# Attention's product with the values: values stationary, two query tiles moving at once

## The diff under test

Before, a turned block of the probabilities was the stationary operand and the values moved: for each block one matmul of 256 columns (high probabilities on high and low values) and one of 128 (low on high). Now the values' block is stationary, and the probabilities move: of two query tiles (a pair, q) and two key blocks (g) at a time, the high and low turned probabilities lie side by side, 256 columns each, and move as one operand of 512. The output comes out turned, 128 values by 256 queries, in two halves of the bank OB: ScalarE copies one, VectorE adds the other. The 64 turns of the outputs go; the sum of squares over the 128 values is now a matmul with ones, 256 columns, once in each of 32 pairs. What is done to an output tile of 128 columns 64 times is done to 256 columns 32 times; the power on GpSimd, before of a column of 128, is now of 128x256, with the addition of epsilon ahead of it on GpSimd. The rooms of PX that hold the probabilities are given out by a table, and the lags are set anew.

```diff
-TURN_LAG = (21, 20, 20, 21)
-HI_LAG = (19, 20, 20, 20)
-LO_LAG = (20, 20, 22, 21)
-PV_LAG = (25, 23, 24, 24)
...
+TURN_LAG = (12, 11, 10, 10)
+TURN_GAP = (8, 6, 4, 3)
+HI_LAG = (0, 0, 0, -1)
+LO_LAG = (1, 1, 1, 0)
+PV_LAG = (4, 4, 4, 4)
+OCOPY_LAG = (5, 5, 5, 5)
+CLAMP_LAG = (6, 6, 6, 6)
+OSQ_LAG = (7, 7, 7, 7)
+OSUM_LAG = (10, 10, 10, 9)
+OVAR_LAG = (11, 11, 11, 10)
+OPOW_LAG = (12, 12, 12, 12)
+ZB_LAG = (14, 15, 15, 15)
...
+def turned_blocks(c, q, j, g):
+    return [(b, i) for b in (2 * g, 2 * g + 1) for i in range(2) if j < c or b <= 2 * q + i]
+def turned_table(c):
+    table = {}
+    for h in range(H):
+        for q in range(2):
+            for j in range(c + 1):
+                for g in range(2 if j < c or q > 0 else 1):
+                    p = score_step(c, h, 2 * q + 1, c) + TURN_LAG[c] + TURN_GAP[c] * (2 * j + g)
+                    table.setdefault(p, []).append((h, q, j, g))
+    return table
...
             # TensorE
-                nb = width(c, t, j) // P
-                for b in range(nb):
-                    first, last = j == 0 and b == 0, j == c and b == nb - 1
-                    blk = 4 * j + b
-                    whole = (OB[:, 0:2 * P], AT[:, u % 2, 0, b, :], VM[:, blk, :])
-                    part = (OB[:, 0:P], AT[:, u % 2, 1, b, :], VM[:, blk, 0:P])
-                    for n, (dst, l, r) in enumerate((whole, part) if first else (part, whole)):
-                        mm = pe.matmul(dst, l, r, start=(first and n == 0), stop=(last and n == 1))
-                mm.then_inc(pv_done, 1)
-            def turn_o(c, h, t):
-                pe.wait_ge(on_ready, tile_at(c, h, t) + 1)
-                wait(pe, tb_free, TURN["o", c, h, t])
-                pe.transpose(TB[:, 0:P], o1[:, :], identf[:, :]).then_inc(ot_done, 1)
+                whole = j < c or len(turned_blocks(c, q, j, g)) == 4
+                blk = 4 * j + 2 * g
+                hi, lo = VM[:, blk, 0:P], VM[:, blk, P:2 * P]
+                hi1, lo1 = VM[:, blk + 1, 0:P], VM[:, blk + 1, P:2 * P]
+                a0, a1 = slice(0, 2 * P), slice(2 * P, (4 if whole else 3) * P)
+                d1 = slice(0 if whole else P, 2 * P)
+                pe.matmul(O2[:, :, :], hi, AT[:, u % 2, :, a0], start=first, stop=False)
+                pe.matmul(O2[:, :, d1], hi1, AT[:, u % 2, :, a1], start=False, stop=False)
+                pe.matmul(O2[:, 0, d1], lo1, AT[:, u % 2, 0, a1], start=False, stop=False)
+                pe.matmul(O2[:, 0, :], lo, AT[:, u % 2, 0, a0], start=False, stop=last).then_inc(pv_done, 1)
+            def sum_squares(c, h, q):
+                pe.wait_ge(osq_done, pair_at(c, h, q) + 1)
+                wait(pe, tb_free, TURN["o", c, h, q])
+                pe.matmul(TB[:, 0:2 * P], onesf[:, :], pair_rooms(c)[1], start=True, stop=True).then_inc(osum_done, 1)
             # GpSimd
-            def o_power(c, h, t):
-                pool.wait_ge(ovar_ready, tile_at(c, h, t) + 1)
-                pool.tensor_tensor(ost[:, 4, :], ost[:, 2, :], nhalf[:, 0:1], ALU.pow).then_inc(opow_done, 1)
+            def o_power(c, h, q):
+                n, OV = pair_at(c, h, q), pair_rooms(c)[2]
+                pool.wait_ge(ovar_ready, n + 1)
+                pool.tensor_scalar(OV, OV, SUBLN_EPS, None, ALU.add).then_inc(oeps_done, 1)
+                pool.wait_ge(oeps_done, n + 1)
+                pool.tensor_tensor(OV, OV, nhalf[:, 0:1].to_broadcast([P, 2 * P]), ALU.pow).then_inc(opow_done, 1)
             # VectorE
+            def o_clamp(c, h, q):
+                n = pair_at(c, h, q)
+                dve.wait_ge(o_copied, n + 1)
+                dve.tensor_tensor(pair_rooms(c)[0], pair_rooms(c)[0], O2[:, 1, :], ALU.add).then_inc(ob_free, 1)
+                dve.wait_ge(ob_free, n + 1)
+                wait(dve, osum_done, n)
+                dve.tensor_scalar(pair_rooms(c)[1], pair_rooms(c)[0], OMAX, -OMAX, ALU.min, ALU.max).then_inc(o_ready, 1)
+            def zb_pair(c, h, q):
+                n, (OT, _, OV, OG, ZF) = pair_at(c, h, q), pair_rooms(c)
                 dve.wait_ge(opow_done, n + 1)
                 wait(dve, zb_lo, n)
+                step(dve.scalar_tensor_tensor(out=ZF, in0=OT, scalar=col[:, COL_SG:COL_SG + 1], in1=OV,
+                                              op0=ALU.mult, op1=ALU.mult))
+                dve.wait_ge(tb_free, TURN["o", c, h, q] + 1)
+                dve.tensor_tensor(ZF, ZF, OG, ALU.mult).then_inc(zf_ready, 1)
```

More of the change, by code:

```diff
@@ L139, in loads_before, with pair_at, turns_in, turns_before @@
     return H * (c - 1 - j) + h
+def pair_at(c, h, q):
+    return 2 * (H * c + h) + q
+def turns_in(c):
+    return 4 * c + 3
+def turns_before(c):
+    return sum(H * turns_in(k) for k in range(c))
+def turned(c, h, q, j, g):
+    return turns_before(c) + h * turns_in(c) + q * (2 * c + 1) + 2 * j + g
+def turned_blocks(c, q, j, g):
+    return [(b, i) for b in (2 * g, 2 * g + 1) for i in range(2) if j < c or b <= 2 * q + i]
 def many_at(c, h, t):
     return 16 * (c - 1) + 4 * h + t
[L147 to L153, removed]
 def wdiff_at(c, h, t):
@@ L172 @@
 SUM_LAG = (5, 5, 5, 5)
-SCALE_LAG = (6, 6, 5, 5)
+SCALE_LAG = (6, 6, 5, 6)
 COMB_LAG = (8, 7, 7, 7)
-TURN_LAG = (21, 20, 20, 21)
-HI_LAG = (19, 20, 20, 20)
-LO_LAG = (20, 20, 22, 21)
-PV_LAG = (25, 23, 24, 24)
[L179 to L187, removed]
+TURN_LAG = (12, 11, 10, 10)
[10 more added lines that the diff above has]
+ZB_LAG = (14, 15, 15, 15)
+ZBHI_LAG = (16, 16, 16, 16)
+ZBLO_LAG = (17, 17, 17, 17)
 Q_LO_AT = 3
@@ L190 @@
 Z_AT = 1
-VTURN_AT = 33
-VHI_AT = 34
-VLO_AT = 35
+VTURN_AT = 42
+VHI_AT = 43
+VLO_AT = 44
 ZCHI_AT = 69
@@ L256, in tiles_at, with turned_at, pairs_at, room_table @@
     return [(h, t) for h, t, j in units_at(c, p) if j == c]
+def turned_table(c):
[7 more added lines that the diff above has]
+    return table
+TURNED = [turned_table(c) for c in range(NCHUNK)]
+def turned_at(c, p):
+    return TURNED[c].get(p, ())
+def pairs_at(c, p):
+    return [(h, q) for h, q, j, g in turned_at(c, p) if j == c and g == q]
+SPARE = 13
+def room_table(c):
+    free = [(r, None) for r in range(SPARE if c == 0 else 4 * KB)]
+    room, last = {}, {}
+    for p in range(SPAN):
+        for j in range(c + 1):
+            for h, t in tiles_at(c, p - COMB_LAG[c] - j):
+                r = room[h, t, j, 1][0]
+                free.append((r, ("comb", unit(c, h, t, j) + 1)))
+                last[r] = p, free[-1][1]
+        for h, q, j, g in turned_at(c, p):
+            if g == 1 or (j == c and q == 0):
+                for i in range(2):
+                    r = room[h, 2 * q + i, j, 0][0]
+                    free.append((r, ("turn", turned(c, h, q, j, g) + 1)))
+                    last[r] = p, free[-1][1]
+        for h, t, j in units_of(c, p - EXP_LAG[c], 0) + units_of(c, p - EXP_ODD[c], 1):
+            for m in range(2):
+                room[h, t, j, m] = free.pop(0)
+    gates = sorted((last.get(r, (0, None)) + (r,) for r in range(2 * KB)), key=lambda x: (x[0], x[2]))
+    return room, [(r, done) for p, done, r in gates]
 HEAD_TAPS = (58, 46, 24, 0)
@@ L287, in tap_table @@
     return table
+ROOMS = [room_table(c) for c in range(NCHUNK)]
 TAPS = [tap_table(c) for c in range(NCHUNK)]
@@ L300, in turn_table @@
                     order["v", c, h] = len(order)
[L301 to L304, removed]
+            for h, q, j, g in turned_at(c, p):
+                order["u", c, h, q, j, g] = len(order)
+            for h, q in pairs_at(c, p - OSUM_LAG[c]):
+                order["o", c, h, q] = len(order)
     return order
 TURN = turn_table()
-LAST_O = [max(TURN["o", c, h, t] for h in range(H) for t in range(NT)) for c in range(NCHUNK)]
+LAST_O = [max(TURN["o", c, h, q] for h in range(H) for q in range(2)) for c in range(NCHUNK)]
 def build(nc, x, x_t, w_stream, cols, final_g, lam_v, out, kd, vd, ws):
@@ L334, in build @@
         QM = ZA[:, 0, 0:2, :]
[L335 removed]
+        AT = ZA[:, 1, :, :].rearrange("p (u a) n -> p u a n", u=2)
         ZB = sb("ZB", [P, 2, KB, CHUNK], F32R)
@@ L417, in build @@
         pv_done, ob_free, o_ready, osq_done = sem("pv_done"), sem("ob_free"), sem("o_ready"), sem("osq_done")
-        ovar_ready, opow_done, on_ready, ot_done = (
-            sem("ovar_ready"), sem("opow_done"), sem("on_ready"), sem("ot_done"))
+        osum_done, ovar_ready, oeps_done, opow_done, zf_ready = (
+            sem("osum_done"), sem("ovar_ready"), sem("oeps_done"), sem("opow_done"), sem("zf_ready"))
+        o_copied = sem("o_copied")
         zb_hi, zb_lo = sem("zb_hi"), sem("zb_lo")
@@ L437, in build, with room, probs, room_free @@
         dve_step = sem("dve_step")
-        def gate_a(m):
-            return PX[:, 0, m % 4, 1 - m // 4, :]
+        def room(r):
+            return PX[:, r // (2 * KB), r // 2 % KB, r % 2, :]
+        def probs(c, h, t, j, m):
+            return room(ROOMS[c][0][h, t, j, m][0])
+        def room_free(eng, done):
+            if done is not None:
```

(158 more changed lines are left out.)

31 lines of the change are left out of this document (3 added, 28 removed).

## The program it belongs to

```python
# q, k: (B, S, H=4, 2, Dh=64); v: (B, S, H, 128)
scores = jnp.einsum("bqhmd,bkhmd->bhmqk", qb, kf)
scores = jnp.where(causal, scores, -jnp.inf)
p = jax.nn.softmax(scores, axis=-1)
a = p[:, :, 0] - lam * p[:, :, 1]
o = jnp.einsum("bhqk,bkhe->bqhe", a, vf)
...
o = rmsnorm(o, subln_g[l], SUBLN_EPS) * (1.0 - lam_init)     # over the head's 128 values
y_b = (o.reshape(b, s, W_B) * jax.nn.silu(b_z)) @ w_b_out[l]
```

## Where the time went without the edit

| | |
|---|---|
| time, median of 3 runs | 2308.67 us (2306.83 to 2308.7) |
| profiled execution, its time | 2308.06 us |
| its span | 2306.3 us |
| TensorE (PE) busy | 2278.6 us, 99% of the span |
| weight loads (PEld) busy | 1860.0 us |
| VectorE (DVE) busy | 1482.0 us, 64% |
| ScalarE (ACT) busy | 748.6 us, 32% |
| GpSimd (POOL) busy | 258.7 us, 11% |
| granted TensorE clock | 0.998 of full speed |
| chain that ended last | PE 95%, DVE 2%, DMA 1%, ACT 1%, issue 1% |

### Profiler output for the unedited kernel

One profiled execution on the slowest core, in us unless ns is written; L12 is line 12 of the kernel. 1 busy time (PEld: TensorE's weight loads), 2 busy tenths in 40 slices (PEclk: granted clock), 3 DMA queues, 4 the chain that ended last, 5 costly groups with the idle time before them and its releaser, 6 DMA issues.

```text
span 2306.3 us, 30415 instructions
## 1 busy us (share of the span) xinstructions
PE 2278.6 (99%) x11248; PEld 1860.0 (81%) x11248; DVE 1482.0 (64%) x3042; ACT 748.6 (32%) x1690; POOL 258.7 (11%) x250
## 2 busy tenths in 40 slices
PE   7999999999999999999999999999999999999998
PEld 6888888878888888888788888888878787888886
DVE  4787867773666665564567667665456666587752
ACT  4333332332333331121344344102135454441021
POOL 3455400100000000010000000001000000000010
PEclk9999999999999999999999999999999999999999
DMA  8877788887555545576644454556664444435555
GB/s 312 275 274 273 269 295 289 289 324 289 187 174 176 182 163 186 198 259 240 239 175 174 163 184 145 183 188 243 253 239 163 152 161 154 155 116 188 191 192 201
DMA packets 90610, 490.84 MB, mean 213 GB/s; under 512 B 9312, under 2 KB 9568, under 8 KB 45408
## 3 DMA queue, kind: packets, MB, share of 16 engines
q1 hardware_dynamic: 90464, 488.90, 59.6%
HBM read 375.61 MB, written 113.25 MB: 212 GB/s over the span
## 4 chain that ended last, share of the span: by engine, by line
PE 95%; DVE 2%; DMA 1%; ACT 1%; issue 1%; SPq 0%; DVEq 0%; ACTq 0%
PE PJ L637 73%; PE SC L696 6%; PE OB L758 5%; PE SC L728 5%; PE TB L737 3%; PE OB L696 1%; PE PJ L696 1%; DMA PX<-x_t 0%; PE TB L764 0%; DMA UC<-x 0%; PE TB L771 0%; DVE ZA L1253 0%; PE SC L637 0%; DVE Wp L1169 0%; PE OB L637 0%
## 5 line engine op out<-in xcount | busy, mean ns | idle before, releaser
L637 PE MATMUL PJ<-hT,Wp 128*128 128x512 f32 x6480 | 1575.6, 395 | 0.5 <-DVE PX L1448 0.5
L637 PEld LDWEIGHTS PJ<-hT,Wp 128*128 128x128 f32 x6480 | 1186.6, 188 | 254.1 <-issue 17.0
L1369 DVE SCALAR_TENSOR_TENSOR ACCS<-UA,col,ACCS 128x512 f32<-128x512 f32 x464 | 358.1, 812 | 0.1
L916 ACT ACTIVATE PX<-SC,negm 128x512 f32<-128x512 f32 (+3 forms) x320 | 196.3, 622 | 93.7 <-DVE negm L1208 73.1
L936 ACT ACTIVATE ZA<-TB 128x512 fp32r<-128x512 f32 (+3 forms) x160 | 85.6, 535 | 394.7 <-PE TB L737 394.6
L1253 DVE TENSOR_TENSOR ZA<-TB,ZA 128x512 fp32r<-128x512 f32 (+3 forms) x160 | 97.6, 610 | 178.4 <-ACT ZA L936 177.6
L1208 DVE TENSOR_REDUCE negm<-SC 128x2 f32<-128x1024 f32 (+3 forms) x160 | 169.2, 1060 | 35.3 <-PE SC L728 33.1
L970 ACT ACTIVATE TG<-PJ,col 128x512 f32<-128x512 f32 x64 | 44.1, 689 | 358.3 <-PE PJ L637 358.3
L758 PEld LDWEIGHTS OB<-VM,ZA 128*128 128x128 f32 x1088 | 145.4, 189 | 11.2
L758 PE MATMUL OB<-VM,ZA 128*128 128x128 f32 (+1 forms) x1088 | 154.1, 281 | 0.0
L696 PE MATMUL SC<-Wp,KM 128*128 128x512 f32 x384 | 121.4, 389 | 0.0
(11 more groups left out here) (172 smaller groups left out, 2016.0 us busy)
## 6 DMA issues: line engine op xcount, KB each, us to landing
Wp<-split_weights SPq DMA_DIRECT2D x264, 1024.0 KB, 4.8
split_weights<-Wp SPq DMA_DIRECT2D x88, 1024.0 KB, 4.9
Wraw<-w_stream SPq DMA_DIRECT2D x88, 512.0 KB, 5.8
KM<-keys SPq DMA_DIRECT2D x24, 512.0 KB, 4.5
VM<-values SPq DMA_DIRECT2D x24, 512.0 KB, 4.2
PX<-x SPq DMA_DIRECT2D x16, 512.0 KB, 6.8
out<-PX SPq DMA_DIRECT2D x16, 512.0 KB, 10.9
keys<-KM SPq DMA_DIRECT2D x12, 512.0 KB, 5.8
```

The costliest lines, as they stand in the source:

```text
L637: mm = pe.matmul(pj(c, r)[:, :], wt, rhs[:, 1 if q == 1 else 0, k, :], start=(n == 0), stop=(n == 3 * ktiles - 1))
L916: a = act.activation(PX[:, t % 2, j, m, 0:w], SC[k][:, m, 0:w], ACT.Exp, bias=negm[:, t % 2, j, m:m + 1], accum_out=lsum[:, t % 2, j, m:m ...
L1369: a = dve.scalar_tensor_tensor(out=acc, in0=src, scalar=col[:, n:n + 1], in1=acc, op0=ALU.mult, op1=ALU.add)
```

## Timing with the edit

Change in run time: +50.8%.

The changed kernel takes 3480.73 us (median of four runs, 3478.66 to 3483.42), against 2308.68 us of before: a ratio of 1.508, 95% interval 1.5054 to 1.5106. It is slower by 1172 us.

The account below looks back on a forecast made before the run. The prediction took TensorE to bound the kernel, busy 2278.6 of 2306.3 us. It summed 2308.7 - 30 - 9 + 14 = 2284 us, and with a few new waits said 2286 us, range 2272 to 2400.

Parts of the forecast that it names:

- I hold a flat cost likelier: GpSimd's power on 128x256: four columns cost more by the spread single columns show, not by their number; faster 0.62.
- strongest way to the other side: GpSimd's power on 128x256: 0.156 us each further column, 40 us a power, TensorE dry, about 3240 us; slower 0.33.
- The sum on TensorE: TensorE's own stream: 30 us less for values, 9 less for output turns, 14 more for squares, giving 2284 us.
- The few new waits on the single turning bank: TensorE at the one bank left for turns: a few new waits, raising 2284 to 2286 us.

## Looking back

### Why the prediction was wrong

**The main cause.** GpSimd's power -1/2 went from one column, 64 times, to 256 columns, 32 times, and costs about 0.16 us for each column: 41.3 us for one of 128x256 (each column 128 values, one in each partition), 1322 us in all, where the 64 of before had cost 48.7 us. VectorE reaches the product that needs it about 5 us after the power began and stands 36 us in the pair that was looked at, 1218 us in all; TensorE stands behind it. With the power of one column and all else of the change left as it is (the norm of the outputs left out), the kernel took 2283.5 us; with one of 96 columns 2669.6 us; and the kernel before, with a power of 128x128 that nothing reads added at 48 output tiles, took 3201.7 us. This is shown, not argued.

**The step that failed: "I hold a flat cost likelier".** The prediction had the right mechanism as its strongest way to the other side: one column at 0.55 us and four at 1.02 us, so 0.156 us for each further one and 40 us for 256. It set that aside because single columns also took up to 1.0 us, so that the four might cost more by the same spread, and gave it one chance in three; its range, 2272 to 2400 us, did not reach the 3240 us of that case. The measured series is a line (means): 0.55 us (1 column), 1.02 (4), 15.8 (96), 20.9 (128), 41.3 (256).

The question was open by the means alone, but not by the trace of before. The single powers and those of four columns (shortest, median and longest in ns), then calls with what VectorE did beside them (start us, us, engine and line, idle before):

```profile
L1086 POOL TENSOR_TENSOR ost<-ost,nhalf x64: 543/636/1009, 64.7 to 2085.2; 128x1 f32<-128x1 f32 x64
...
L1090 POOL TENSOR_TENSOR lnst<-lnst,nhalf x4: 1017/1018/1018, 430.6 to 2201.9; 128x4 f32<-128x4 f32 x4
...
626.70 0.74 DVE L1369 SCALAR_TENSOR_TENSOR ACCS<-UA,col,ACCS 128x512 f32<-128x512 f32 x1
626.87 0.99 POOL L1086 TENSOR_TENSOR ost<-ost,nhalf 128x1 f32<-128x1 f32 x1 [7.76 <-DVE ost L1269]
...
1150.46 0.55 POOL L1086 TENSOR_TENSOR ost<-ost,nhalf 128x1 f32<-128x1 f32 x1 [57.13 <-DVE ost L1269]
...
430.61 1.02 POOL L1090 TENSOR_TENSOR lnst<-lnst,nhalf 128x4 f32<-128x4 f32 x1 [102.47 <-DVE lnst L1407]
431.66 0.16 DVE L1412 TENSOR_TENSOR lnst<-lnst 128x4 f32<-128x4 f32 x1 [1.13 <-POOL lnst L1090]
```

Of the 64 single powers 32 took 0.54 to 0.55 us, 29 took 0.99 to 1.01 us and three 0.72 to 0.78 us. Each of the 29 began while VectorE was running a multiplication and addition of two tensors in SBUF (L1369 or L1246), as at 626.87; each of the three, while it was scaling such a tensor (L1363 or L1366); none of the 32 did. All four powers of four columns ran while VectorE stood, so the single ones to compare them with are those of 0.55 us: the difference is one of width. Why VectorE's work lengthens a power no run here shows; the two only go together.

The Trainium skill, "GPSIMD Engine Reference", section 3.1, puts an elementwise operation with two inputs at about 2.6 cycles for each element, which for 256 columns at the 1.2 GHz that the section reckons with would be an estimate of 0.55 us. For the subtraction of 128x256 the trace has 0.73 us, near it; for the power 41.3 us, some 57 times the subtraction. That figure of the Trainium skill is one of an addition, and the measurement decides for the power.

**The size of the other side.** For a cost by the column the prediction gave 3240 us, with 30 us of standing TensorE in each pair. Measured are 3480.7 us. Against the kernel with one column the span grew by 1195.7 us, 37.4 us for each pair. Of these 35.1 us are standing: the idle time of TensorE (span less busy) went from 27.4 to 1150.2 us. The other 2.3 us are matmuls at a lower clock: TensorE's busy time went from 2254.4 to 2327.3 us for the same 10736 matmuls, and its mean granted clock from 0.999 to 0.834 of full speed. The estimate left out the clock, and took it that TensorE can go on without VectorE for longer than the 7 us by which the standing is shorter than the power and its addition (42.2 us).

**The sum on TensorE was right.** The prediction summed 30 us less for the product with the values, 9 us less for the turns of the outputs and 14 us more for the sum of squares, to 2284 us; with the power narrow the kernel took 2283.5 us. The four matmuls of 1536 columns that took the place of eight, in the kernel with the power of one column, between matmuls of the projection:

```profile
1725.61 0.39 PE L853 MATMUL OB<-ZA,VM 128*128 128x512 f32 x1
1725.83 0.39 PE L854 MATMUL OB<-ZA,VM 128*128 128x512 f32 x1
1726.06 0.28 PE L855 MATMUL OB<-ZA,VM 128*128 128x256 f32 x1
1726.18 0.28 PE L856 MATMUL OB<-ZA,VM 128*128 128x256 f32 x1
1726.30 2.00 PE L729 MATMUL PJ<-hT,Wp 128*128 128x512 f32 x8
```

From start to start they take 0.22 to 0.23 us for 512 columns and 0.12 for 256, 0.69 us together, where the eight had cost 0.92; right behind a turn of the probabilities they take 0.78 us. Added from start to start over the whole trace, the matmuls of this product took 128.1 us before and take 99.4 us now: 28.7 us less, near the 30 that were counted. The span is 24.5 us shorter, so the rest of the change costs TensorE about 4 us, where the prediction had 5 (14 for the sums of squares less 9 for the turns); the two were not measured apart. By chunk of 512 positions this kernel gains 1.1, 4.5, 7.2 and 11.7 us over before: the gain grows with the number of key chunks, as a gain in this product must.

**The few new waits on the single turning bank**, for which the prediction added 2 us, hardly came: the kernel with the power of one column has 0.9 us of them.

### What to carry to other kernels

When an operation gets wider, price it for each element, on its own engine and for its own function, before its neighbours are counted. Two rows of the same operation at different widths are enough for a slope, if calls are compared that ran under like conditions: where single calls spread, look at what other engines did beside each before taking the spread for scatter. An engine that was busy for 11% of the span, and off the critical path, can come to set the end when one of its operations grows, if an engine that TensorE depends on reaches its result in a fixed order: ask how long the order can wait, here about 7 us.

To make room, move the consumer later. With a power of 96 columns the kernel took 2669.6 us, and 2397.3 us when VectorE came 11 or 15 steps later to what needs it, in all pairs but the last of each chunk: in chunks 1 to 3 the loss against the power of one column went from 80 to 99 us for a chunk to 9 to 11 us, the one pair left in its place. But look at what stands behind the long operation in its own engine's order too: in chunk 0, where GpSimd also splits the streamed weights behind the power, 83 us of loss stayed.

### What was not expected of the hardware

The power on GpSimd is slow out of proportion: 0.16 us for each column of 128, against 0.73 us for a whole subtraction of 256 columns on the same engine.

A stall of TensorE costs more than its length. In the stretch behind the 34 us stall the granted clock was 0.50, the level of 1.2 GHz, and then 0.91 in the next 5 us; over the kernel that made 2.3 us for each pair, and with a power of 96 columns, whose stalls are of some 10 us, still 2.5 us for each. The Trainium skill, "TensorE: Matmul & The Clock Gate", section "What's actually happening", names 1.2 GHz as the state of the idle engine; the granted clock here agrees.
